# Projection and expert stages of a two-block transformer kernel: the order of the small products, and how expert weights are cut into tiles

## The diff under test

It does four things. The sums of squares come ahead of the adaLN products; in the first layer the whole chain of sums, root and spread does, and in the second the spread stands between the two picks. ScalarE copies the adaLN rows 2 and 3 after the fourth chunk has been shifted, where it copied them ahead of the third and the fifth. A gate/up tile holds four input chunks of 512 columns of both gate and up, and a down tile four input chunks of all 1,024 columns; TensorE waits for a tile and marks it used at every fourth chunk. In the stage's last down tile, which is loaded in two halves, the wait for the second half stands before the seventh chunk, where it stood before the fifth.

```diff
@@ -417,32 +417,52 @@
                 pe.wait_ge(K.rowread.h, K.rowread.at(place + 1))
                 return ada_pick(K, pe, rows[:, place * 512:(place + 1) * 512], PICKED, 8 * t, False, place == 3)
 
+            def squares_summed():
+
+                if first:
+                    pe.wait_ge(K.toksquared.h, K.toksquared.at(2))
+                for k in range(KC):
+                    g = 32 * (k % 4)
+                    m = pe.matmul(K.PS[g:g + 32, SCALE, :], K.ones[:, 0:32], squares[:, k, :], start=k < 4, stop=k >= 4, skip_group_check=True,
+                                  tile_position=(0, g))
+                K.mark(m, K.summed)
+
+            def sums_turned():
+
+                pe.wait_ge(K.sumread.h, K.sumread.at(1))
+                for t in range(4):
+                    m = pe.matmul(K.PS[:, TOKEN, t:t + 1], K.tmp[:, t * P:(t + 1) * P], K.ones[:, 0:1], start=t == 0, stop=t == 3,
+                                  skip_group_check=True)
+                K.mark(m, K.summed)
+
+            def scale_spread():
+
+                pe.wait_ge(K.tokroot.h, K.tokroot.at(1))
+                for t in range(4):
+                    m = pe.matmul(K.PS[:, SCALE, t * P:(t + 1) * P], token[:, 4 + t:5 + t].broadcast_to([P, P]), K.ident,
+                                  start=t == 0, stop=t == 3, skip_group_check=True)
+                K.mark(m, K.tokspread)
+
+            def conditioned(t):
+
+                K.arrived(pe, n0 + t)
+                K.mark(ada_product(K, pe, sil, n0 + t, ADA + t), K.used)
+
+            squares_summed()
             if first:
+                sums_turned()
+                scale_spread()
                 pe.wait_ge(K.act2.h, K.act2.at(1))
-            K.arrived(pe, n0)
-            K.mark(ada_product(K, pe, sil, n0, ADA), K.used)
-            if first:
-                pe.wait_ge(K.toksquared.h, K.toksquared.at(2))
-            for k in range(KC):
-                g = 32 * (k % 4)
-                m = pe.matmul(K.PS[g:g + 32, SCALE, :], K.ones[:, 0:32], squares[:, k, :], start=k < 4, stop=k >= 4, skip_group_check=True,
-                              tile_position=(0, g))
-            K.mark(m, K.summed)
-            K.arrived(pe, n0 + 1)
-            K.mark(ada_product(K, pe, sil, n0 + 1, ADA + 1), K.used)
-            pe.wait_ge(K.sumread.h, K.sumread.at(1))
-            for t in range(4):
-                m = pe.matmul(K.PS[:, TOKEN, t:t + 1], K.tmp[:, t * P:(t + 1) * P], K.ones[:, 0:1], start=t == 0, stop=t == 3,
-                              skip_group_check=True)
-            K.mark(m, K.summed)
+                conditioned(0)
+            else:
+                conditioned(0)
+                sums_turned()
+            conditioned(1)
             pe.wait_ge(K.rowread.h, K.rowread.at(1))
             ada_pick(K, pe, rows[:, 0:512], PICKED, 0, True, False)
+            if not first:
+                scale_spread()
             K.mark(pick(2, 1), K.picked)
-            pe.wait_ge(K.tokroot.h, K.tokroot.at(1))
-            for t in range(4):
-                m = pe.matmul(K.PS[:, SCALE, t * P:(t + 1) * P], token[:, 4 + t:5 + t].broadcast_to([P, P]), K.ident,
-                              start=t == 0, stop=t == 3, skip_group_check=True)
-            K.mark(m, K.tokspread)
             K.arrived(pe, n0 + 2)
             w = K.slot(n0 + 2).rearrange("p (k f) -> p k f", k=KC)
             for k in range(KC):
@@ -516,20 +536,28 @@
                 a_.wait_ge(K.tokens.h, K.tokens.count)
                 K.mark(a_.activation(squares[:, 4:8, :], R[:, 4:8, :], ACT.Square), K.toksquared)
             a_.activation(K.tmp[:, 1023:1024], K.ones[:, 0:1], ACT.Sqrt)
+            def root():
+
+                a_.wait_ge(K.tokinv.h, K.tokinv.at(1))
+                K.mark(a_.activation(token[:, 4:8], token[:, 0:4], ACT.Sqrt), K.tokroot)
+
+            if first:
+                root()
             a_.wait_ge(K.used.h, n0 + 1)
             row(0)
+            if not first:
+                root()
             a_.wait_ge(K.used.h, n0 + 2)
             row(1)
-            a_.wait_ge(K.tokinv.h, K.tokinv.at(1))
-            K.mark(a_.activation(token[:, 4:8], token[:, 0:4], ACT.Sqrt), K.tokroot)
             for k in range(KC):
-                if k in (2, 4):
-                    a_.wait_ge(K.adadone.h, K.adadone.at(k // 2))
-                    row(1 + k // 2)
                 for s, done in enumerate((K.even, K.odd)):
                     here = H[:, k, s * SEQ:(s + 1) * SEQ]
                     a_.wait_ge(K.tokscaled.h, K.tokscaled.at(2 * k + s + 1))
                     K.mark(a_.activation(here, here, ACT.Identity, bias=shift[:, k, s:s + 1]), done)
+                if k == 3:
+                    for t in range(2):
+                        a_.wait_ge(K.adadone.h, K.adadone.at(t + 1))
+                        row(2 + t)
             a_.wait_ge(K.dve2.h, K.dve2.at(1 + one_more))
             K.load(a_, loads)
             for h in range(heads):
@@ -1069,16 +1097,16 @@
         def _(pe):
             def gate_up(e, hf):
                 n = first(e) + 2 * hf
-                K.arrived(pe, n)
-                K.arrived(pe, n + 1)
-                w = [K.slot(n + j).rearrange("p (k f) -> p k f", k=KC) for j in range(2)]
                 for k in range(KC):
+                    if k % 4 == 0:
+                        K.arrived(pe, n + k // 4)
+                        w = K.slot(n + k // 4).rearrange("p (k j f) -> p k j f", k=4, j=2)
                     x = M.XS[e // 4 % 2][:, k, e % 4, 0:S * CAP]
                     for j in range(2):
-                        m = pe.matmul(K.PS[64 * j:64 * j + S * CAP, hf, :], x, w[j][:, k, :], start=k == 0, stop=k == KC - 1,
+                        m = pe.matmul(K.PS[64 * j:64 * j + S * CAP, hf, :], x, w[:, k % 4, j, :], start=k == 0, stop=k == KC - 1,
                                       tile_position=(0, 64 * j))
-                        if k == KC - 1:
-                            K.mark(m, K.used)
+                    if k % 4 == 3:
+                        K.mark(m, K.used)
 
             def turn_hidden(e):
                 pe.wait_ge(K.dve.h, K.dve.at(2 * e + 2))
@@ -1091,20 +1119,20 @@
 
             def down_up(e):
                 n = down(e)
-                K.arrived(pe, n)
-                K.arrived(pe, n + 1)
                 pe.wait_ge(K.act2.h, K.act2.at((1 + S) * e + 1))
                 if e >= 1:
                     pe.wait_ge(K.dve2.h, K.dve2.at(S * e))
-                w = [K.slot(n + j).rearrange("p (k f) -> p k f", k=KC) for j in range(2)]
                 for k in range(KC):
-                    if k == KC // 2 and n + 1 in K.split:
+                    if k % 4 == 0:
+                        K.arrived(pe, n + k // 4)
+                        w = K.slot(n + k // 4).rearrange("p (k j f) -> p k j f", k=4, j=2)
+                    if k == 6 and n + 1 in K.split:
                         pe.wait_ge(K.rest.h, 16 * (layer + 1))
                     for j in range(2):
-                        m = pe.matmul(K.PS[64 * j:64 * j + S * CAP, 3 + j, :], hT[:, k, 0:S * CAP], w[j][:, k, :],
+                        m = pe.matmul(K.PS[64 * j:64 * j + S * CAP, 3 + j, :], hT[:, k, 0:S * CAP], w[:, k % 4, j, :],
                                       start=k == 0, stop=k == KC - 1, tile_position=(0, 64 * j))
-                        if k == KC - 1:
-                            K.mark(m, K.used)
+                    if k % 4 == 3:
+                        K.mark(m, K.used)
 
             added = 0
             for e in range(NE + 1):
@@ -2545,7 +2573,7 @@
         w_in, ada = ([(TILE, T[name][layer, t]) for t in range(n)] for name, n in (("w_in", 3), ("ada_w", 12)))
         K.tiles += ada[0:3:2] + w_in[1:2] + ada[1:4:2] + w_in[2:3] + w_in[0:1] + ada[4:10]
         K.tiles += [(TILE, T["w_out"][layer, t]) for t in range(2)] + ada[10:12]
-        gu = [[(TILE, w[layer, e, h]) for h in range(2) for w in (T["gate"], T["up"])] for e in range(NE)]
+        gu = [[(TILE, T["gate_up"][layer, e, h, k]) for h in range(2) for k in range(2)] for e in range(NE)]
         dn = [[(TILE, T["down"][layer, e, h]) for h in range(2)] for e in range(NE)]
         K.tiles += gu[0]
         for e in range(1, NE):
@@ -2567,7 +2595,7 @@
 
 WORK = 16896
 INS = ["xT", "ctxT", "cT", "consts1", "consts2", "vec1", "dft_n", "pool_m", "w_fourier", "w_pool", "w_router", "ada_w", "w_in", "w_out",
-       "gate", "up", "down", "vec2", "f1_in", "f1_out", "mix_in", "rw_w_up", "rw_a_up", "rw_g_up", "vres_down", "vres_up",
+       "gate_up", "down", "vec2", "f1_in", "f1_out", "mix_in", "rw_w_up", "rw_a_up", "rw_g_up", "vres_down", "vres_up",
        "br_a", "br_b", "mix_out", "f2_in", "f2_out"]
 
 
@@ -2712,7 +2740,9 @@
     T["w_fourier"], T["w_pool"], T["w_router"] = c(I["w_fourier"]), c(I["w_pool"]), c(I["w_router"])
     for name in ("ada_w", "w_in", "w_out"):
         T[name] = col_tiles(I[name])
```

(4 more changed lines are left out.)

## The program it belongs to

```python
for i in range(DEPTH):
    sh1, sc1, g1, sh2, sc2, g2 = jnp.split((sc @ ada_w[i] + ada_b[i])[:, None, :], 6, axis=-1)
    csh1, csc1, cg1, csh2, csc2, cg2 = jnp.split((scc @ ada_w[i] + ada_b[i])[None, None, :], 6, axis=-1)
    hx = modulate(x, norm1_g[i], sh1, sc1)       # rms norm * (1 + scale) + shift
    hc = modulate(ctx, norm1_g[i], csh1, csc1)   # 256 more tokens of context
    px_all = hx @ w_in[i]
    ...                                          # attention, Fourier and pooling mix
    x_new = x_new + g2 * expert_choice_ffn(modulate(x_new, norm2_g[i], sh2, sc2), ...)

def expert_choice_ffn(h, w_router, w_gate, w_up, w_down):   # 16 experts, 32 tokens each
    ...
    a = jnp.einsum('becd,edf->becf', xs, w_gate)            # 1024 -> 1024
    u = jnp.einsum('becd,edf->becf', xs, w_up)
    y = jnp.einsum('becf,efd->becd', jax.nn.silu(a) * u, w_down)
```

## The kernel as it stood

| what | before |
|---|---|
| median of 3 runs | 3006.67 us |
| profiled execution, own time | 3000.37 us |
| its span | 2998.4 us |
| TensorE (PE) busy | 2787.0 us (93%) |
| weight loads (PEld) busy | 1940.4 us (65%) |
| VectorE, ScalarE busy | 742.5 us, 438.1 us |
| HBM read | 688.45 MB, 230 GB/s over the span |

### Its profile

One profiled execution on the slowest core, in us unless ns is written; L12 is line 12 of the kernel. 1 busy time (PEld: TensorE's weight loads), 2 busy tenths in 40 slices (PEclk: granted clock), 3 DMA queues, 4 the chain that ended last, 5 costly groups with the idle time before them and its releaser, 6 DMA issues. The chain is left out here.

```text
span 2998.4 us, 36638 instructions
## 1 busy us (share of the span) xinstructions
PE 2787.0 (93%) x16122; PEld 1940.4 (65%) x16122; DVE 742.5 (25%) x1547; ACT 438.1 (15%) x896; POOL 0.2 (0%) x4
## 2 busy tenths in 40 slices
PE   7999989888898988888999999999999999899998
PEld 3665433333566332223888888888888888787887
DVE  1242112111232101012111456421121133653112
ACT  2032111111222110001000312110010022121000
POOL 0000000000000000000000000000000000000000
PEclk9999999999999999999999999999999999999999
DMA  8333899999754999999344432134434353303340
GB/s 338 129 157 147 365 428 427 428 428 427 319 225 171 427 427 428 426 429 426 134 153 174 158 127 86 71 117 150 162 132 164 135 201 113 141 8 122 131 164 28
DMA packets 59384, 691.54 MB, mean 231 GB/s; under 512 B 10384, under 2 KB 13072, under 8 KB 14448
## 3 DMA queue, kind: packets, MB, share of 16 engines
q1 hardware_dynamic: 55408, 685.59, 56.8%
q10 hardware_dynamic: 3840, 3.93, 0.4%
HBM read 688.45 MB, written 1.05 MB: 230 GB/s over the span
## 5 line engine op out<-in xcount | busy, mean ns | idle before, releaser
L1376 PE MATMUL banks<-main,weight_ring 128*128 128x256 f32 x2560 | 559.4, 379 | 6.6 <-DVE main L1471 6.6
L1376 PEld LDWEIGHTS banks<-main,weight_ring 128*128 128x128 f32 x2560 | 486.1, 190 | 74.0 <-issue 8.1
L1078 PE MATMUL banks<-weight_ring,main 128*64 128x512 f32 (+1 forms) x1520 | 470.1, 611 | 25.5 <-DMA weight_ring<-in_up 21.3
L1387 PE MATMUL banks<-main,weight_ring 128*128 128x256 f32 x1408 | 310.4, 379 | 0.0
L1387 PEld LDWEIGHTS banks<-main,weight_ring 128*128 128x128 f32 x1408 | 267.5, 190 | 36.4
L1580 PE MATMUL banks<-main,weight_ring 128*128 128x256 f32 x1248 | 274.8, 380 | 0.0
L1580 PEld LDWEIGHTS banks<-main,weight_ring 128*128 128x128 f32 x1248 | 236.0, 190 | 35.3 <-issue 4.0
L1104 PE MATMUL banks<-weight_ring,main 128*32 128x512 f32 (+1 forms) x752 | 238.0, 619 | 21.3 <-issue 21.3
L1078 PEld LDWEIGHTS banks<-weight_ring,main 128*64 128x64 f32 (+1 forms) x1520 | 134.4, 126 | 177.7 <-issue 177.1
L1467 DVE TENSOR_TENSOR main<-banks,tmp 128x256 f32<-128x256 f32 x88 | 37.3, 424 | 697.3 <-PE banks L1376 695.3
L1200 DVE TENSOR_TENSOR main<-banks,main 64x512 f32<-64x512 f32 (+1 forms) x64 | 44.3, 692 | 512.3 <-ACT main L1166 512.3
(11 more groups left out here) (395 smaller groups left out, 2746.2 us busy)
## 6 DMA issues: line engine op xcount, KB each, us to landing
weight_ring<-in_up SPq DMA_DIRECT2D x60, 2048.0 KB, 31.0
weight_ring<-in_down SPq DMA_DIRECT2D x45, 2048.0 KB, 28.6
weight_ring<-in_f_in SPq DMA_DIRECT2D x44, 2048.0 KB, 8.0
weight_ring<-in_gate SPq DMA_DIRECT2D x35, 2048.0 KB, 25.4
weight_ring<-in_mix_in SPq DMA_DIRECT2D x24, 2048.0 KB, 8.2
weight_ring<-in_ada_w SPq DMA_DIRECT2D x22, 2048.0 KB, 16.3
weight_ring<-in_f_out SPq DMA_DIRECT2D x44, 1024.0 KB, 4.8
constants<-in_gate SPq DMA_DIRECT2D x15, 2048.0 KB, 27.1
```

Of the source, the lines that this page charges most:

```text
L1078: m = pe.matmul(K.PS[64 * j:64 * j + S * CAP, hf, :], x, w[j][:, k, :], start=k == 0, stop=k == KC - 1, tile_position=(0, 64 * j))
L1376: m = pe.matmul(K.PS[:, 4 + c, g * SEQ:(g + 1) * SEQ], w[:, k, g, c * P:(c + 1) * P], H[:, k, :], start=g + k == 0, stop=g == 1 and k == K ...
L1387: m = pe.matmul(K.PS[:, o // 2, (o % 2) * SEQ:(o % 2 + 1) * SEQ], w[:, c, o * P:(o + 1) * P], hid[:, b, c, :], start=first and c == 0 and ...
```

## A guess before measuring

The weight stream, with DMA engines fully taken at 428 GB/s, was taken to bound the expert stages. About 6.5 us a layer, 13 us over two, and about nothing from the projection gave 2993 us, range 2985.5 to 3000.5.

## Timing with the edit

Change in run time: -0.84%.

The changed kernel takes 2978.16 us (median of six runs, 2975.80 to 2992.69) where the kernel before takes 3005.82 us beside it. The ratio is 0.9916, 95% interval 0.9902 to 0.9931: 0.84% faster, some 25 us. The profiled execution took 2975.80 us with a span of 2973.8 us, 24.6 us shorter than the span of before.

What follows compares the result with a forecast made beforehand.

Steps and rivals of the forecast that it cites:

- The main cause: Expert stages: the weight stream starting sooner and less work behind the last tile gain about 6.5 us a layer.
- The head: Start of each expert stage: a buffer is free after half the first product group, moving the stream about 3.5 us sooner.
- The tail: End of each expert stage: half the down products run while the second tile lands, counted as 3 us.
- The projection gives about nothing: Projection before the experts: removed waits and the moved sums net about zero to minus 1 us.
- the row copies: Projection: copying the adaLN rows after the fourth chunk removes the 1.60 us wait, once per layer.
- the sums: Program's start: adaLN products move behind sum, root and spread, 1 to 3 us lost; second layer's vector work costs 0.5 us.
- the danger: Expert stages: TensorE waiting tile by tile clocks low, falls behind the stream, some 20 us, 3013 us; slower had chance 0.03.

## Afterwards

### Why the prediction was right in direction and too small

The forecast was 2993 us, some 14 us less: 13 us from the expert stages and 0 to 1 us from the projection. The kernel took 2978.16 us against 3005.82, ratio 0.9916 (0.9902 to 0.9931). The profiled executions differ by 24.6 us: 16.3 us are gained in the expert stages and 8.6 us in the projection, and the second block is 0.3 us longer.

**The main cause was named rightly: the expert tiles.** A tile now holds four input chunks of both operands of a pair, and TensorE waits for each tile and releases it on its own. With the tiles alone changed, the two expert stages were 16.1 us shorter and the kernel took 2989.38 us beside 3002.95. The weight stream moves 426 GB/s from the first refill to the last wait for a tile in the first layer, before and after, and takes as long (421.95 and 421.70 us), so only its start and what follows its end can move. The Trainium skill, "DMA: Bandwidth & Descriptors", section "Where 436 GB/s comes from", gives 435 GB/s as the ceiling of the SBUF ports, and says that between HBM and SBUF the HBM side binds lower, at some 358 GB/s. The trace is close to the first figure and above the second: 428 GB/s from HBM in the middle of the stage.

**The head was sized rightly.** Forecast: the first refill 3.5 us sooner in each layer, as a buffer is free after half of the first product group. Measured: 3.69 us behind the first expert product instead of 7.08, and 5.36 instead of 8.76 in the second layer, 3.4 us each. With the early release alone, and the waits for both tiles kept together, the stages were 3.67 and 3.91 us shorter.

**The tail was sized too small in the first layer.** Forecast: 3 us a layer, as half of the down products run while the second tile lands. Measured from the end of the next to last expert's last down wait to the copy of its products: 8.83 us before and 3.70 after, 7.11 and 3.67 in the second layer, a gain of 5.1 and 3.4 us. With the waits split alone, and both tiles still released together, the stages were 5.55 and 3.99 us shorter. Half the products is 3.5 us; the other 1.6 us in the first layer is clock. Before, a wait of 2.66 us for both tiles was followed by 4 us at a granted clock of 0.57 (the levels are 1.2 and 2.4 GHz); after, waits of 1.33 and 1.16 us are each followed by 3.65 us at 1.00. The wait by itself does not bring the low clock: one expert earlier the same 2.66 us were followed by down products at 1.00 (705.65 to 712.60 us of the kernel before). The Trainium skill, "TensorE: Matmul & The Clock Gate", section "HAM oscillation", describes short product groups between DMA waits that each begin at the low clock; the trace before agrees for the group at 735.00 us and not for the one before it, and in the trace after, with the same wait cut in two, the low clock is gone. The later wait for the second half of the stage's last down tile gained nothing: no wait for a tile stands there before or after.

**The step that failed is "The projection gives about nothing".** Its terms were -1.6 us a layer for the wait that the row copies cause, +1 to +3 us for the sums at the start, and +0.5 us in the second layer: about nothing in all, where the projection became 8.6 us shorter.

- The row copies were mis-sized. With adaLN rows 2 and 3 copied behind the fourth chunk and nothing else changed, the stretches from the first modulated chunk to the experts were 3.6 us shorter in each layer, and every profiled kernel that has them is at least 2.8 us below every one that lacks them in both. The wait of 1.60 us is a little under half. Another 1.7 us in each layer stand in products that run at a higher granted clock: in the second layer the last four chunks of the first w_in tile ran at 0.78 (7.6 us) and run at 1.00 (5.9 us), and in the first layer the products around the heads' sums went from 0.72 (12.2 us) to 0.84 (10.5 us). The last 0.3 us are not placed. The forecast counted the wait and left out what the products behind it cost at the low clock.
- The sums were sized about rightly and did not matter. Alone they made the first modulated chunk 3.0 us later at the start and 0.7 us later in the second layer, and the kernel took 3005.78 us beside 3006.14, ratio 0.9998. In the changed kernel they cost 0.9 us at the start and 0.7 us later, against the same kernel without them.

**The forecast of the danger was wrong way round.** The strongest way to end slower was more low clock from waiting tile by tile. Over the first layer's whole expert stage the granted clock is 1.00 in the four profiled kernels that wait tile by tile, and 0.97 to 0.98 in the four that wait for both tiles. In the middle of the stage this was worth nothing, because the stream sets the pace: with both tiles released late the clock was the same 1.00 and the stream the same 428 GB/s.

What is not settled: how the row copies change the clock some 50 us later in the first layer; what made the stretch from the first layer's experts to the second layer's first modulated chunk 0.96 us shorter (it took 20.1 to 22.5 us over all profiled kernels); and 3 us between the medians' difference (27.7 us) and the profiled executions' (24.6 us). The second block, with the same instructions in every kernel here, took between 1579.3 and 1586.1 us in the eight profiled executions, which is enough to hide them; TensorE's busy time in it goes along, from 1529.6 to 1537.7 us for the same products.

### What to carry to other kernels

Where a saturated stream of weights sets the pace, look at its two ends: how much must be used up before the first buffer is released, and how much work is left behind the last wait. Cutting tiles along the contraction, so that both operands of a pair share a tile, shortened both ends here without moving a byte more, and it paid at the ends only. When a short wait ahead of matrix products is taken away, read the granted clock of the products behind it as well; here that was worth as much as the wait.

### What the runs showed of the hardware that was not expected

In the first layer's experts a wait of 2.66 us ahead of a product group was followed by 4 us at a granted clock of 0.57; waits of 1.33 and 1.16 us with 3.65 us of products between them were followed by 1.00. All four profiled kernels with the short waits kept 1.00 through that stage, and none of the four with the long ones did. And the end part of the program, unchanged, varied by 6.8 us between profiled executions, more than some of the effects measured here: stretches of the trace told the kernels apart where the total times did not.
